# Hybrid decoder layer: VectorE adds four chunks of squares for one sum matmul a quarter in the projection; the last products in four groups of columns; other gates for loads

## The diff under test

In the projection, for groups 2 to 6, VectorE adds the four chunks of squares of a quarter to one (in two steps, through a float32 buffer), and TensorE does one sum matmul for the quarter instead of four. The last products go in four groups of columns, 384, 256, 256 and 132, instead of three, 384, 384 and 260; the matmuls that sum a quarter's squares come two units later than before. Query units are computed in the order of column groups 1, 2, 0, and gates of some loads are moved.

```diff
+FG = [(0, 384), (384, 640), (640, 896), (896, 1028)]
...
+        self.rt2 = sb("rt2", [128, 2, 384], F32, o)
...
     def pe_stat(self, key, q, sq, n):
...
+        if key[0] == "a" and key[1] >= 2:
+            pe.wait_ge(*self.sqs(key, q))
+            pe.matmul(out=self.bank[k % 2][:, 0:n], lhsT=self.cb("ones"), rhs=sq[:, 0, 0:n], start=(q == 0), stop=(q == 3)).then_inc(self.stq.up(key, q), 1)
+            return
...
     def pe_queries(self):
-        for gi in range(3):
+        for gi in (1, 2, 0):
             self.pe_q_unit(0, gi)
             self.pe_q_unit(1, gi)
...
-        for gi, (lo, hi) in enumerate(GROUPS):
+        for gi, (lo, hi) in enumerate(FG):
             for dc in range(16):
                 bk = self.pe_room(("FT", gi, dc))
...
-                if dc in (5, 9, 13):
+                if dc in (7, 11, 15):
                     self.pe_stat(("f", gi), dc // 4 - 1, self.sqf[(dc // 4 - 1) % 2], hi - lo)
-                if dc == 1 and gi:
-                    self.pe_stat(("f", gi - 1), 3, self.sqf[1], GROUPS[gi - 1][1] - GROUPS[gi - 1][0])
-        self.pe_stat(("f", 2), 3, self.sqf[1], 260)
+                if dc == 3 and gi:
+                    self.pe_stat(("f", gi - 1), 3, self.sqf[1], FG[gi - 1][1] - FG[gi - 1][0])
+        self.pe_stat(("f", 3), 3, self.sqf[1], 132)
...
+    def add_squares(self, eng, key, q, sq, n):
+
+        eng.wait_ge(*(self.sqs(key, q - 1) if q else self.rot(("k", key[1] - 1), "b")))
+        eng.wait_ge(*self.sqd(key, q))
+        eng.tensor_tensor(out=self.rt2[:, :, 0:n], in0=sq[:, 0:2, 0:n], in1=sq[:, 2:4, 0:n], op=ALU.add).then_inc(self.sqh.up(key, q), 1)
+        eng.wait_ge(*self.sqh(key, q))
+        eng.tensor_tensor(out=sq[:, 0, 0:n], in0=self.rt2[:, 0, 0:n], in1=self.rt2[:, 1, 0:n], op=ALU.add).then_inc(self.sqs.up(key, q), 1)
...
     def dve_proj(self):
...
+            if g >= 1:
+                for q in range(4):
+                    self.add_squares(dve, ("a", g + 1), q, self.sq[q % 2], GA[g + 1][2])
             for q in range(4):
                 self.dve_scaled(g + 1, q)
...
     def dve_ffn(self):
...
-                if gi and dc in (4, 7, 10, 13):
-                    self.dve_last(gi - 1, (4, 7, 10, 13).index(dc))
+                if gi == 1 and dc in (6, 9, 12, 15) or gi >= 2 and dc in (6, 9, 12):
+                    self.dve_last(gi - 1, dc // 3 - 2)
+            if gi >= 2:
+                self.dve_last(gi - 1, 3)
         for q in range(4):
-            self.dve_last(2, q)
+            self.dve_last(3, q)
...
     def pool_proj(self):
...
-        g.wait_ge(*self.d_x[5](1, 1))
+        g.wait_ge(*self.d_x[4](1, 0))
         for i in range(3, 8):
             self.load_chunk(i, self.w_in_l[16 + i], "k")
...
     def pool_rows(self):
         g = self.nc.gpsimd
+        g.wait_ge(*self.nx("2", 0, 1))
+        g.wait_ge(*self.mm("WO", 3, 7))
         for ft in range(4):
-            g.wait_ge(*self.mm("WO", 3, 4 + ft))
             self.load_ahead(0, ft)
-        g.wait_ge(*self.mm("WO", 3, 13))
-        g.dma_start(out=self.Kcm[:, :, :, :].rearrange("p s h k -> p (s h k)"), in_=self.cmem_k).then_inc(self.d_km.up(), 16)
-        g.dma_start(out=self.Vcm[:, :, :, :].rearrange("p s k c -> p (s k c)"), in_=self.cmem_v).then_inc(self.d_vm.up(), 16)
+        g.wait_ge(*self.mm("WO", 3, 9))
         for ft in range(3):
             self.load_ahead(1, ft)
         g.wait_ge(*self.mm("WO", 3, 15))
         self.load_ahead(1, 3)
+        self.load_mem_caches()
         g.wait_ge(*self.mm("SM", 1))
+        g.wait_ge(*self.nx("2", 2, 2))
         for ft in range(4):
             self.load_ahead(2, ft)
...
     def sp_proj(self):
...
-        sp.wait_ge(*self.d_w[1]("k"))
+        sp.wait_ge(*self.d_w[0]("k"))
         for q in range(4):
             self.sp_x(1, q)
```

More of the change, by code:

```diff
@@ L484, in plan @@
                         add(("F2", j, dc, gi), "A" if j == 0 else "D")
-        for gi in range(3):
+        for gi in range(4):
             for dc in range(16):
@@ L494, in plan @@
                                                     ("s3", 1), ("s2", 3), ("s4", 1), ("s3", 2), ("s4", 2), ("s3", 3), ("s4", 3)]
-                    + [("f", gi) for gi in range(3)]):
+                    + [("f", gi) for gi in range(4)]):
             self.stats[key] = len(self.stats)
@@ L662, in flags @@
         self.evA = mk("unit_left_act"); self.evD = mk("unit_left_dve")
+        self.sqh = mk("squares_halved"); self.sqs = mk("squares_added")
         self.sqd = mk("squared"); self.ln = mk("log_of_mean"); self.rsd = mk("root"); self.hq = mk("rows_scaled")
@@ L856, in pe_q_unit @@
         bk = self.pe_room(("Q", i, gi))
-        if gi == 0:
+        if gi == (1 if i < 2 else 0):
             pe.wait_ge(*self.d_w[i]("q"))
@@ L2037, in dve_last @@
         dve = self.nc.vector
-        lo, hi = GROUPS[gi]
+        lo, hi = FG[gi]
         n = hi - lo
@@ L2045, in dve_last @@
         dve.wait_ge(*self.nrm("f", gi, q))
-        dve.wait_ge(*self.d_xf[k % 5](k, (1, 2, 3)[gi]))
+        dve.wait_ge(*self.d_xf[k % 5](k, (1, 2, 3, 3)[gi]))
         for c in range(4):
@@ L2072, in dve_ffn @@
                 dve.wait_ge(*self.mm("FT", gi, dc))
-                dve.wait_ge(*self.evD(self.unit["F2", NJ - TAIL - 1, dc, gi]))
+                dve.wait_ge(*self.evD(self.unit["F2", NJ - TAIL - 1, dc, (0, 1, 2, 2)[gi]]))
                 dve.tensor_tensor(out=y, in0=y, in1=self.bk(("FT", gi, dc))[:, 0:hi - lo], op=ALU.add).then_inc(self.evD.up(self.unit["FT", gi, dc]), 1)
-                if gi and dc in (4, 7, 10, 13):
-                    self.dve_last(gi - 1, (4, 7, 10, 13).index(dc))
+                if gi == 1 and dc in (6, 9, 12, 15) or gi >= 2 and dc in (6, 9, 12):
+                    self.dve_last(gi - 1, dc // 3 - 2)
+            if gi >= 2:
+                self.dve_last(gi - 1, 3)
         for q in range(4):
-            self.dve_last(2, q)
+            self.dve_last(3, q)
     def program_pool(self):
@@ L2198, in pool_rows, with load_mem_caches @@
         self.load_ahead(1, 3)
+        self.load_mem_caches()
         g.wait_ge(*self.mm("SM", 1))
+        g.wait_ge(*self.nx("2", 2, 2))
         for ft in range(4):
             self.load_ahead(2, ft)
+    def load_mem_caches(self):
+        g = self.nc.gpsimd
+        g.dma_start(out=self.Kcm[:, :, :, :].rearrange("p s h k -> p (s h k)"), in_=self.cmem_k).then_inc(self.d_km.up(), 16)
+        g.dma_start(out=self.Vcm[:, :, :, :].rearrange("p s k c -> p (s k c)"), in_=self.cmem_v).then_inc(self.d_vm.up(), 16)
     def pool_ffn(self):
@@ L2470, in sp_final @@
             rows_in(k)
-        for k in range(12):
+        for k in range(16):
             gi, q = k // 4, k % 4
-            lo, hi = GROUPS[gi]
+            lo, hi = FG[gi]
             sp.wait_ge(*self.nx("f", gi, q))
-            if k + 5 < 12:
+            if k + 5 < 16:
                 rows_in(k + 5)
@@ L2485, in sp_final @@
         sp.wait_ge(*self.d_po(1))
-        sp.wait_ge(*self.d_y[0](10))
-        sp.wait_ge(*self.d_y[1](11))
+        sp.wait_ge(*self.d_y[0](14))
+        sp.wait_ge(*self.d_y[1](15))
 def _build():
@@ L2510, in _tokens_first @@
     out = []
-    for lo, hi in GROUPS:
+    for lo, hi in FG:
         out.append(a[:, 16 * lo:16 * hi].reshape(128, 16, hi - lo).transpose(2, 1, 0).reshape(-1, D))
```

## What the kernel has to compute

```python
def rmsnorm(x, g):
    xf = x.astype(jnp.float32)
    y = xf * lax.rsqrt(jnp.mean(xf * xf, axis=-1, keepdims=True) + EPS) * g.astype(jnp.float32)
    return y.astype(x.dtype)

    h = rmsnorm(x, g_mix_pre)
    proj = jnp.einsum('ntd,de->nte', h, w_in)          # pool | q | k | v, 1024 each
    ...                                                # rope, pooling mixer, dilated attention
    x = x + rmsnorm(jnp.einsum('nte,ed->ntd', mixed, w_out), g_mix_post)
    x = x + rmsnorm(memory_attention(rmsnorm(x, g_mem_pre), mem_k, mem_v, w_xq, w_xo), g_mem_post)
    hf = jnp.square(jax.nn.relu(jnp.einsum('ntd,df->ntf', rmsnorm(x, g_ffn_pre), w_ff1)))
    x = x + rmsnorm(jnp.einsum('ntf,fd->ntd', hf, w_ff2), g_ffn_post)
```

## Baseline

| what | value |
|---|---|
| device time, median of 3 runs | 1694.65 us (1690.8 to 1698.92) |
| the profiled execution | 1699.66 us; span of its slowest core 1698.6 us |
| spans of the 8 cores | 1676.1 to 1698.6 us |
| TensorE busy | 1592.0 us, 94% |
| VectorE busy | 677.5 us, 40% |
| ScalarE busy | 534.3 us, 31% |
| 512 KB reads `xr<-x_scr`, issue to landing | 5.9 us, median of 12 |
| 512 KB loads `w<-w_ff_l`, issue to landing | 21.1 us, median of 12 |
| VectorE, 384 columns, float32 (line 1737) | 0.55 us |

### Its profile

How to read it: one execution, slowest core, us unless ns; L and a number is a source line. 1 busy time by engine, 2 the same in 40 slices (tenths; PEclk the granted TensorE clock), 3 DMA queues, 4 the chain that set the end, 5 groups by cost and what they waited for, 6 DMA issues and landing times.

```text
span 1698.6 us, 32486 instructions; the slowest of 8 cores (1676.1 to 1698.6 us)
## 1 busy us (share of the span) xinstructions
PE 1592.0 (94%) x12064; PEld 1112.8 (66%) x12064; DVE 677.5 (40%) x1374; ACT 534.3 (31%) x1046; POOL 71.7 (4%) x142
## 2 busy tenths in 40 slices
PE   4899999999889997888999999999999999999994
PEld 1446565566788886777866666666666666666563
DVE  2213421227561536665204235522553245324267
ACT  3123321111583465666461221122112211221120
POOL 2000000201101000000000000000000000000000
PEclk9899999999999999999999999999999999999997
DMA  9955496997969428837283425252525243434346
GB/s 217 190 174 154 140 163 161 193 199 140 232 126 192 119 91 214 163 116 170 75 155 63 94 57 100 51 100 50 100 50 100 57 94 62 89 64 87 94 143 163
DMA packets 79801, 212.36 MB, mean 125 GB/s; under 512 B 6688, under 2 KB 46496, under 8 KB 75168
## 3 DMA queue, kind: packets, MB, share of 16 engines
q0 software_dynamic: 18064, 112.18, 37.3%
q1 hardware_dynamic: 57552, 83.39, 17.4%
q10 hardware_dynamic: 4032, 14.71, 2.2%
HBM read 281.10 MB, written 39.22 MB: 189 GB/s over the span
## 4 chain that ended last, share of the span: by engine, by line
PE 83%; DVE 7%; DMA 6%; issue 2%; ACT 2%; DVEq 0%; ACTq 0%; SPq 0%; POOL 0%; POOLq 0%
PE bank L1199 25%; PE bank L1216 21%; PE bank L760 7%; PE bank L747 6%; PE bank L989 5%; PE bank L1230 4%; PE bank L860 3%; PE bank L844 3%; PE bank L732 2%; DMA xr<-x_scr 2%; DMA w<-w_ff_l 2%; DMA wall<-w_in_l 2%; PE bank L1070 2%; DVE Y L1947 1%; PE bank L948 1%
## 5 line engine op out<-in xcount | busy, mean ns | idle before, releaser
L1199 PE MATMUL bank<-mixed,w 128*128 128x384 bf16 (+2 forms) x3264 | 455.3, 301 | 7.7 <-DMA w<-w_ff_l 7.2
L1199 PEld LDWEIGHTS bank<-mixed,w 128*128 128x128 bf16 x3264 | 319.4, 98 | 138.2 <-issue 8.2
L1216 PE MATMUL bank<-hid,w 128*128 128x384 bf16 (+1 forms) x2496 | 364.7, 309 | 0.0
L1216 PEld LDWEIGHTS bank<-hid,w 128*128 128x128 bf16 x2496 | 243.3, 97 | 119.3
L2068 DVE TENSOR_TENSOR YA<-YA,bank 128x384 f32<-128x384 f32 (+1 forms) x288 | 138.4, 509 | 418.5 <-PE bank L1216 409.4
L1663 ACT ACTIVATE rl<-bank 128x384 f32<-128x384 f32 (+2 forms) x204 | 89.4, 438 | 576.2 <-PE bank L1199 576.2
L2068 DVE TENSOR_TENSOR YB<-YB,bank 128x384 f32<-128x384 f32 (+1 forms) x288 | 138.5, 509 | 29.2 <-PE bank L1216 19.8
L747 PE MATMUL bank<-hT,wall 128*128 128x384 bf16 (+2 forms) x832 | 130.4, 317 | 14.9 <-DVE hT L1726 9.7
L989 PE MATMUL bank<-mixed,wo 128*128 128x256 bf16 (+1 forms) x1024 | 122.1, 277 | 1.3 <-DVE mixed L1918 1.3
L747 PEld LDWEIGHTS bank<-hT,wall 128*128 128x128 bf16 x832 | 82.5, 100 | 60.9 <-issue 26.5
L760 PE MATMUL bank<-wall,hT 128*128 128x512 bf16 x544 | 120.4, 383 | 0.0
(11 more groups left out here) (163 smaller groups left out, 1201.9 us busy)
## 6 DMA issues: line engine op xcount, KB each, us to landing
w<-w_ff_l POOLq DMA_DIRECT2D x29, 2048.0 KB, 14.4
wall<-w_in_l POOLq DMA_DIRECT2D x32, 512.0 KB, 21.1
x_scr<-Y ACTq DMA_DIRECT2D x24, 512.0 KB, 6.4
wo<-w_out_l POOLq DMA_DIRECT2D x16, 512.0 KB, 18.1
x<-xp SPq DMA_DIRECT2D x8, 768.0 KB, 10.2
x<-xm SPq DMA_DIRECT2D x8, 768.0 KB, 10.4
xr<-x_scr SPq DMA_DIRECT2D x12, 512.0 KB, 5.9
w<-w_ff_l POOLq DMA_DIRECT2D x12, 512.0 KB, 21.1
```

Of the source, the lines that this page charges most:

```text
L1199: m = pe.matmul(out=bk[:, 0:hi - lo], lhsT=w[:, ft, c, :], rhs=self.mixed[:, c, lo:hi], start=(c == 0), stop=(c == 15))
L1216: m = pe.matmul(out=bk[:, 0:hi - lo], lhsT=self.w2[k % 4][:, cc, dc * 128:(dc + 1) * 128], rhs=self.hid[j % 3][:, cc, lo:hi], start=(cc == ...
```

## A guess before measuring

TensorE, busy 94% of the span, was taken to bound the kernel. Gains of 7.8 + 3.7 + 3 + 8.7 + 4 + 8 = 35 us, 30 kept for reappearing waits, gave 1664 us, between 1652 and 1679.

## Measured

The kernel now needs 1.1% less time.

| | before | changed |
|---|---|---|
| device time, median of 4 runs each | 1696.48 us (1690.8 to 1698.92) | 1677.61 us (1673.86 to 1678.3) |
| ratio, 95% interval | | 0.9889 [0.9858, 0.9920] |
| span of the slowest core in the profiled run | 1698.6 us | 1676.7 us |
| mean of the eight cores' spans | 1690.0 us | 1671.0 us |

The kernel is 18.9 us (1.1%) faster. 1677.6 us lies just inside the upper end of the predicted range, and the gain is less than two thirds of the 30 us forecast.

The account below looks back on a forecast made before the run.

Parts of the forecast that it names:

- Sums of squares: Projection, groups 2 to 6: one sum matmul a quarter instead of four takes 7.8 us off TensorE's path over 20 quarters.
- a unit of 16 matmuls runs between two sums: Projection: VectorE's two additions, about 1.5 us a quarter, stay mostly hidden behind the TensorE unit between sums.
- Queries: Query units: filling banks in the order VectorE empties them, 1, 2, 0, removes a 3.7 us TensorE wait.
- Head: Head: asking for the fourth weight chunk several microseconds earlier, competing with two row transfers, returns 3 of a 5.1 us wait.
- Middle: Middle: block 1's weights no longer queue behind the memory caches, 8.7 us; a row read avoids block 2's weights, 4 us.
- Tail: Last products: last group narrows from 260 to 132 columns, shortening its quarters and TensorE's waits for squares; 8 us counted.
- The way in which I had seen the time end on the other side: Late block 0 weights or caches, and TensorE waiting for both additions at 20 quarters, 30 us more: 1705 us; slower 0.03.

## Afterwards

### Why the prediction was right in its direction and its gain 11 us too large

Forecast were 1664 us and a gain of 30 us; measured were 1677.6 us and 18.9 us. The main cause of the gain lies in three places, read as means over the cores of the times between the first matmuls of the stages: the order of the query units (61.5 to 56.0 us), the gates in the middle (325.5 to 316.8 us), and the tail with its later sums (119.3 to 111.6 us). They make 21.9 us; with 0.9 more in the attention and 3.2 us lost at the head and in the projection that is 19.6, of 19.0 by which the mean of the cores' spans fell. For the queries (undone together with the head's gates, which act in another stretch) and for the tail's sums an edit undone showed the cause; in the middle it was not told apart which gate brings what. The forecast time came out inside its range although one term of it failed and another came out by luck. The first part of the change, VectorE's additions in the projection, gave nothing: with the four sum matmuls put back and all else changed, the kernel took 1673.1 us, a ratio to before of 0.984 against 0.989 with the additions.

**Sums of squares, forecast 7.8 us, a loss of 2 to 3.4 us instead. This is the step that failed.** The saving of a quarter was sized rightly: the matmul behind a sum of 384 columns starts 0.16 to 0.17 us after it, where four sum matmuls took 0.65. Over the whole projection TensorE's busy time fell by 5.0 us, not 7.8, and its waits grew by 7.0 us, both against the kernel with four sum matmuls put back. Wrong was the sentence that a unit of 16 matmuls runs between two sums, so that most of the additions stay hidden. It holds for the second to fourth quarter of a stage. The first quarter's additions stand behind the key rotation in VectorE's order, and the rotation needs TensorE's second unit of the stage, while the sum is due after the third. TensorE waited 1.9, 1.6, 1.2 and 1.5 us in the four key stages, 6.2 us in all on six of the eight cores, and ran at a lower granted clock after it in places (0.81 where an undisturbed core had 1.00). The projection took 218.7 to 220.5 us in five kernels with these additions, 215.3 us with the four sum matmuls put back, and 217.7 us before, where three cores waited 4 us for late rows. With only the first two quarters' additions moved ahead of the rotation it took 211.7 us, and the kernel 1668.1 us. That is 3.6 us less than with four sum matmuls, just under half of the forecast's term (5.0 us by the time of the whole kernel). So all of the loss, and the part of the term that can be had, hung on the order of VectorE's work.

**Queries, forecast 3.7 us for a wait that the new order of the units removes, measured 5.5.** Right, and mis-sized: I counted the wait and not what follows it. The 43 us after the wait ran at a mean granted clock of 0.96 before, and 4% of 43 us is 1.7 us, which with 3.7 makes 5.4; the changed kernel had no wait there and a granted clock of 1.00 throughout. With the old order put back the stretch was 61.5 us again on all eight cores.

**Head, forecast 3 us of gain from asking for the fourth weight chunk earlier, measured none.** The earlier weights did take their wait away, 1.6 to 6.0 us before and none on seven of the eight cores after. But the waits for squares and for scaled rows grew by more, 2.2 and 3.1 us in the mean, as the rows of the second token group landed later: the slowest of their four reads took 15.8 to 18.0 us on the eight cores in place of 10.2 to 12.7. On one core before, TensorE waited 5.97 us for weights; on another of the changed kernel it waited 5.21 us for squares of late rows, then 1.2 to 1.3 us at a time for scaled rows. The head took 59.9 us before and 59.8 to 62.1 us in six kernels with the new gates; with the old gates put back it took 59.3.

**Middle, forecast 12.7 us from loading block 1's weights ahead of the memory caches and block 2's after a row read, measured 8.7.** The 7.2 us wait for block 1's weights vanished as forecast, but it was the longest of the eight cores; their mean was 3.5. With the 12.17 us read beside block 2's weights gone too, the waits for squares of the middle fell from 16.1 to 3.3 us on the slowest cores. Missed was a wait of 8.4 to 10.3 us that arose on all cores: a residual-row read of 512 KB took 15.7 to 17.6 us, as it now ran beside the last of block 1's weights and the caches. Missed too was where the first part of the gain came from. Block 0's weights had met a row read that took 17.2 us; their new gate took 8.3 us out of the output projection. With the old gate put back that stretch rose by 9.0 us and the waits for squares to 7.6 to 10.9, but the next stretch fell by 5.9, and with the caches ahead of block 1 again a wait for weights of 7.3 to 14.3 us replaced the one for rows. Each undoing alone left the middle within 3.1 us of the changed kernel, although both together, with block 2's gate, are worth 6 to 9. The waits stand in for each other, and terms added up singly overstate them. What block 2's gate does by itself was not run.

The Trainium skill's page "DMA: Bandwidth & Descriptors", section "Issuing engines are not separate DMA queues", says that transfers started by different engines run on the same 16 DMA engines and interleave. The traces agree: single row reads issued by SyncE took 16.1 us (changed kernel) and 17.2 us (before) beside loads that GpSimd had issued, with a median of 5.5 us over the twelve reads on the changed kernel's slowest core.

**Tail, forecast 8 us, measured 7.7.** The size came out by luck, the reason did not. I counted mostly the narrow last group: its quarters did shrink from 1.24 + 1.69 us to 0.70 + 1.16, but the time from the last product's matmul to the end fell by only 1.4 us (21.3 to 19.9), where I had 4.5. The other 6.3 us came before it, from the first to the last matmul of the last products (98.0 to 91.7), where TensorE's waits for squares fell from 5.0 to 0.9 us on the slowest cores. And with the four groups kept and only the sum matmuls back at their old places, two units earlier, the tail took 119.6 us, as long as before, and TensorE's waits for squares, 4.9 us in the whole tail of the changed kernel, were 9.5. What counts is that a sum's squares are ready when TensorE comes to it. That early sums wait more beside four groups than beside three (9.5 against 7.0 us) may come from the shorter units or from VectorE's scaling, which stayed at its later places; the runs do not tell. Later sums with the old three groups were not measured.

The way in which I had seen the time end on the other side, late weights and waits at each of 20 quarters, held in a weaker form: TensorE waited at four quarters rather than twenty, which took back one term and not all, and block 0's weights came in time.

### What to carry to other kernels

When work moves from a busy engine to an idle one, look at what stands ahead of it in the idle engine's program, not at its busy share: additions of 1.5 us a quarter cost 6.2 us of waits in four stages because the first quarter's stood behind a rotation, and moving them ahead of it brought 7.0 us. A reduction that waits on TensorE holds up all units behind it, so place it where its input is ready: two units later was worth 8.0 us at the end of this kernel. Gates on transfers are to be tried together: undoing either of two in the middle cost 3.1 us or less, since the wait only moved.

### What the runs showed of the hardware that was not expected

A 512 KB row read took 5.5 us in the median, 17.2 us beside four loads of 512 KB (before) and 15.7 to 17.6 us beside one of 512 KB and two of 1 MB (changed kernel). A wait of TensorE of 3.7 us, ended at 319.4 us, was followed by 43 us at a mean granted clock of 0.96 (so partly at the lower of the two levels, 1.2 GHz, and otherwise at 2.4 GHz), which made the wait's cost half as large again. And the cores spread: in the kernel before, three of eight (2, 4 and 7) took 222.6 to 222.9 us for the projection where three others (3, 5 and 6) took 212.8 to 213.9. On those three cores each of the third group's four row reads took 33 to 34.5 us to land, on the other five the median was 27.9 to 30.8 us.
